# The pooled branch's small weight: multiplied into the branch weight instead of into the pooled differences

## What was changed

`wbd` (now transposed on the host, loaded as float32 into `wbf`, earlier in the plan) is scaled by the channels' pooling scale on VectorE into a bfloat16 `wbd` that has a place of its own. In the gate stage, once for every two column blocks, TensorE multiplies it with the two pooled slices of the branch weight, and ScalarE writes the product over them in their slot (`fold`); the fold stands in the plan ahead of the third gate of the first tile. The first branch product waits for it. The differences are written straight into `pa`, whose place was that of the first heads' q, and so wait for the scores that read it. The product `p2` on the differences, its eviction and its two buffers are gone.

```diff
--- before.py
+++ after.py
@@ -214,6 +214,7 @@
     negmask_bf = new("negmask_bf", [128, 128], BF16)
     cinv = new("cinv", [128, 32], F32)
     umat = new("umat", [128, 128], BF16)
+    wbd = new("wbd", [128, 2, 128], BF16)
 
     xt = [at("x", [128, 8, TT], F32, XR + 16384 * t) for t in range(NTT)]
     xr_ = Area(XR, 49152)
@@ -240,8 +241,7 @@
     aT = mr.put("aT", [128, 16 + S], F32)
     sA = mr.put("sA", [128, 528], F32)
     sB = mr.put("sB", [128, 528], F32)
-    dT = [mr.put("dT", [128, 512], BF16) for i in range(2)]
-    wbd = mr.put("wbd", [128, 2, 128], BF16)
+    wbf = mr.put("wbf", [128, 2, 128], F32)
     t16 = mr.put("t16", [128, 16], F32)
     onb = [mr.put("on", [128, 4, 2, 64], BF16) for i in range(2)]
     rcb = [mr.put("rc", [128, 2, 4], F32) for i in range(2)]
@@ -480,13 +480,8 @@
     def pooling(l):
         def one(fc, t):
             take(fb, ("p1", l, fc, t), s.acopy, (l, fc, t))
-            dtr.take((l, fc, t), s.pwbd, (l, fc, t))
-            return [[("p1", l, fc, t, 0)], [("p1", l, fc, t, 1)]], [[], [("psum", l, fc, t)], [], [], [("pdiff", l, fc, t)], [], [], [lambda: two(fc, t)]]
-
-        def two(fc, t):
-            take(fb, ("p2", l, fc, t), s.pacopy, (l, fc, t))
-            step("p2", l, fc, t)
-            ended[fb.last] = len(plan)
+            return [[("p1", l, fc, t, 0)], [("p1", l, fc, t, 1)]], [[], [("psum", l, fc, t)], [], [], [("pdiff", l, fc, t)]]
+
         return [(2, lambda fc=fc, t=t: one(fc, t)) for fc in range(2) for t in range(NTT)]
 
     def gelu(e):
@@ -724,12 +719,14 @@
             run_with(qkv(l, 0, 0, low4) + forget(l, 0), sides(mix_norm(0, 1, fb)))
             step("init", l, 1)
             step("gvw", l)
+            step("poolw", l)
             run_with(qkv(l, 1, 0, low4, "qk") + qkv(l, 0, 1, low4) + qkv(l, 1, 0, low4, "v") + forget(l, 1), sides(mix_norm(0, 2, fb)))
             run_with(qkv(l, 1, 1, low4) + qkv(l, 0, 2, low4) + forget(l, 2), sides(mix_norm(0, 3, fb)))
         else:
             run_with(qkv(l, 0, 0, low4) + forget(l, 0) + qkv(l, 1, 0, low4, "qk") + qkv(l, 0, 1, low4) + forget(l, 1), sides(mix_norm(l, 3, fb)))
             step("init", l, 1)
             step("gvw", l)
+            step("poolw", l)
             run_with(qkv(l, 1, 0, low4, "v") + qkv(l, 1, 1, low4) + qkv(l, 0, 2, low4) + forget(l, 2), [])
         step("mload", l)
         run_with(qkv(l, 1, 2, low4) + qkv(l, 0, 3, low4) + forget(l, 3), [])
@@ -743,7 +740,7 @@
         more = one_step("wf", l + 1) if l + 1 < n_layers else []
         pool_ = pooling(l)
         jobs = [rows(1) + allqkv(1, 3) + mem_norm(l, flow) + one_step("wcm", l) + one_step("init", l, 2)
-                + one_step("poolw", l) + both(allqkv(2), pool_[:3] + gate_v(l) + kvs(l)[:4]) + rows(2) + more
+                + one_step("wbds", l) + both(allqkv(2), pool_[:3] + gate_v(l) + kvs(l)[:4]) + rows(2) + more
                 + one_step("vrs", l), [],
                 pool_[3:5] + both(allqkv(3), pool_[5:]) + rows(3), both(kvs(l)[4:], gate_u(l) + mixes(l))]
         attention(l, flow, jobs)
@@ -753,6 +750,9 @@
             for t in range(NTT):
                 for br in range(3):
                     e = (l, j, t, br)
+                    if j % 2 == t == 0 and br == 2:
+                        take(every8, ("fold", l, j // 2), s.fold, (l, j // 2))
+                        step("fold", l, j // 2)
                     take(every8, ("gate",) + e, s.sig, e)
                     Txr.take(("gate",) + e, s.added if br == 1 else s.merged, (l, j, t))
                     step("gate", *e)
@@ -1037,13 +1037,14 @@
                     m = mm(ps[:, b, :], lhsT=w[:, dc, fc * 128:fc * 128 + 128], rhs=A[:, dc, cols(t)], start=dc == 0, stop=dc == 7)
                 if half == 1:
                     m.then_inc(s.ppool.sem, s.ppool.up((l, fc, t)))
-            elif k == "p2":
-                l, fc, t = st[1:]
+            elif k == "fold":
+                l, jp = st[1:]
                 b = freed(st)
-                e.wait_ge(s.wbd, l)
-                e.wait_ge(s.pooled, (l, fc, t))
-                mm(ps[:, b, :], lhsT=wbd[:, fc, :], rhs=dT[dtr.got[l, fc, t][0]][:, :], start=True,
-                   stop=True).then_inc(s.pwbd.sem, s.pwbd.up((l, fc, t)))
+                w = wsl[weights(("b", l, jp))]
+                e.wait_ge(s.wbds, l)
+                for fc in range(2):
+                    m = mm(ps[:, b, fc * 256:fc * 256 + 256], lhsT=wbd[:, fc, :], rhs=w[:, fc, :], start=True, stop=True)
+                m.then_inc(s.pfold.sem, s.pfold.up((l, jp)))
             elif k == "gv":
                 l, cp, half = st[1:]
                 b = freed(("gv", l, cp)) if half == 0 else bank["gv", l, cp][0]
@@ -1095,8 +1096,10 @@
                 b = freed(st)
                 w = wsl[weights(("b", l, j // 2))]
                 buf, k0, nk = ((pa, 0, 2), (ao, 2, 4), (sc, 6, 2))[br]
+                if br == 0:
+                    e.wait_ge(s.fold, (l, j // 2))
                 for kc in range(nk):
-                    e.wait_ge((s.pacopy, s.ao, s.mixed)[br], (l, kc, t))
+                    e.wait_ge((s.pooled, s.ao, s.mixed)[br], (l, kc, t))
                     m = mm(ps[:, b, :], lhsT=w[:, k0 + kc, j % 2 * 128:j % 2 * 128 + 128], rhs=buf[:, kc, cols(t)], start=kc == 0, stop=kc == nk - 1)
                 m.then_inc(s.branch.sem, s.branch.up((l, j, t, br)))
             elif k == "wo":
@@ -1262,12 +1265,11 @@
                     e.wait_ge(s.pooled, (l, 0, min(t + 1, 3)))
                 act(out=aT[:, 16 + t * TT:16 + t * TT + TT], in_=ps[:, bank["p1", l, fc, t][0], :], func=AF.Identity, scale=1.0,
                     bias=0.0).then_inc(s.acopy.sem, s.acopy.up((l, fc, t)))
-            elif k == "p2":
-                l, fc, t = st[1:]
-                e.wait_ge(s.pwbd, (l, fc, t))
-                e.wait_ge(s.vecs, 0)
-                act(out=pa[:, fc, cols(t)], in_=ps[:, bank[st][0], :], func=AF.Identity, scale=col(l * VPL + 32 + fc),
-                    bias=0.0).then_inc(s.pacopy.sem, s.pacopy.up((l, fc, t)))
+            elif k == "fold":
+                l, jp = st[1:]
+                e.wait_ge(s.pfold, (l, jp))
+                act(out=wsl[w_at["b", l, jp][0]][:, 0:2, :], in_=at3(ps[:, bank[st][0], :], 256), func=AF.Identity, scale=1.0,
+                    bias=0.0).then_inc(s.fold.sem, s.fold.up((l, jp)))
             elif k == "half":
                 u = st[1:]
                 e.wait_ge(s.pgate_v if u[0] == "gv" else s.pgate_u, u[1:])
@@ -1431,6 +1433,12 @@
                 l, hc, Qi = u = st[1:]
                 e.wait_ge(s.turned, u)
                 copy(ao[:, hc, cols(Qi)], ps[:, bank[st][0], :]).then_inc(s.ao.sem, s.ao.up(u))
+            elif k == "wbds":
+                l = st[1]
+                e.wait_ge(s.wbd, l)
+                for fc in range(2):
+                    a = ts(out=wbd[:, fc, :], in0=wbf[:, fc, :], scalar1=col(l * VPL + 32 + fc), scalar2=None, op0=ALU.mult, op1=ALU.bypass)
+                a.then_inc(s.wbds.sem, s.wbds.up(l))
             elif k == "psum":
                 l, fc, t = u = st[1:]
                 o, hh = 16 + t * TT, 14 if fc == 1 else 2
@@ -1445,7 +1453,8 @@
             elif k == "pdiff":
                 l, fc, t = u = st[1:]
                 o = 16 + t * TT
-                d_ = dT[freed(dtr.got[u])]
+                d_ = pa[:, fc, cols(t)]
+                e.wait_ge(s.score, (l, 0, t, 4 * t + 3))
                 e.wait_ge(s.pair2, u)
                 e.wait_ge(s.gpool, u + (3 if fc else 1,))
                 for p0, buf, win in ((0, sA, 8 if fc else 2), (64, sB, 16 if fc else 4)):
@@ -1623,7 +1632,7 @@
                     e.wait_ge(s.ff2, (l - 1, 3, 7, 3, 0))
                 alone(s.ginit, (l, "aT"))
                 h.memset(aT[:, 0:16], 0.0).then_inc(s.ginit.sem, s.ginit.up((l, "aT")))
-                h.dma_start(out=wbd[:, :, :], in_=pool_wbd[l]).then_inc(s.wbd.sem, s.wbd.up(l, 16))
+                h.dma_start(out=wbf[:, :, :], in_=pool_wbd[l]).then_inc(s.wbd.sem, s.wbd.up(l, 16))
             elif k == "nadd" and norm_of[st[1]][5][st[2]] == "pool":
                 n, j = st[1:]
                 tw = norm_of[n][4]
@@ -1815,7 +1824,7 @@
     pool_wbd = np.zeros((DEPTH, 128, 2, 128), np.float32)
     for g in range(4):
         gi = g % 2
-        pool_wbd[:, gi * 64:(gi + 1) * 64, g // 2, gi * 64:(gi + 1) * 64] = pw[:, g]
+        pool_wbd[:, gi * 64:(gi + 1) * 64, g // 2, gi * 64:(gi + 1) * 64] = pw[:, g].transpose(0, 2, 1)
     return {
         "w_qkv": np.ascontiguousarray(np.asarray(inp["w_in"], np.float32)[:, :, OFF_Q:OFF_F]
                                       .reshape(DEPTH, 8, 128, 3, 4, 128).transpose(0, 3, 4, 2, 1, 5)).reshape(DEPTH, 3, 4, 128, 1024),
```

(10 more changed lines are left out.)

## The program it belongs to

```python
def pool_mixer(a, w, scale):
    # group g: trailing mean over POOL_WINDOWS[g] = (2, 4, 8, 16) positions minus the token,
    # per-group linear map, per-channel scale
    ...
        outs.append((cg[:, 1:] - lo) / cnt - af[..., sl])
    d = jnp.stack(outs, axis=2).astype(a.dtype)  # (B,S,G,GD)
    y = jnp.einsum('bsgc,gcd->bsgd', d, w).reshape(B, S, POOL_WIDTH)
    return y * scale

def reference(...):
    for l in range(DEPTH):
        h = rmsnorm(x, norm_mix_g[l])
        proj = h @ w_in[l]
        a = proj[..., OFF_A:OFF_Q]
        ...
        gates = jax.nn.sigmoid(proj[..., OFF_G:] + b_gate[l])  # (B,S,3D)
        y_a = pool_mixer(a, pool_w[l], pool_scale[l]) @ w_branch_a[l]
        y_b = forgetting_attention(q, k, v, logf).reshape(B, S, FOX_WIDTH) @ w_branch_b[l]
        y_c = spatial_gating(zc, sgu_norm_g[l], sgu_w[l], sgu_b[l]) @ w_branch_c[l]
        merged = gates[..., :D] * y_a + gates[..., D:2 * D] * y_b + gates[..., 2 * D:] * y_c
        x = x + merged @ w_out[l]
        ...
```

## The kernel as it stood

| | before |
|---|---|
| median of 3 runs | 2375.28 us |
| the profiled execution's own time | 2375.82 us |
| its span (slowest core) | 2374.3 us |
| TensorE (PE) busy | 2290.2 us, 96% |
| weight loads (PEld) busy | 1145.7 us, 48% |
| VectorE (DVE) busy | 1188.0 us, 50% |
| ScalarE (ACT) busy | 932.4 us, 39% |
| GpSimd (POOL) busy | 280.1 us, 12% |
| granted TensorE clock, by core | 0.988 to 0.993 |
| share of TensorE in the chain that ended last | 88% |

### Its profile

The page is one execution under the profiler, slowest core; times in us unless marked ns, Lnnn a source line. Parts: engine busy times, 40 slices in busy tenths (PEclk is TensorE's granted clock), DMA queues, the critical chain, the costliest instruction groups (busy, mean ns, idle before and its releaser), DMA issues.

```text
span 2374.3 us, 39425 instructions; the slowest of 8 cores (2364.5 to 2374.3 us)
## 1 busy us (share of the span) xinstructions
PE 2290.2 (96%) x13948; PEld 1145.7 (48%) x13948; DVE 1188.0 (50%) x1877; ACT 932.4 (39%) x1422; POOL 280.1 (12%) x296
## 2 busy tenths in 40 slices
PE   7899999999999999999998989999999999999998
PEld 3575654445444444444455756444444444444444
DVE  5664454444457434344665545444445564334356
ACT  5586753234443121202347868222264430303024
POOL 3201200002000010000122021000020000100000
PEclk9999999999999999999999999999999999999998
DMA  8403453325500355231312306434363005732003
GB/s 193 72 4 44 55 134 36 36 36 89 89 1 1 48 66 65 36 45 40 116 39 31 42 12 73 116 43 47 48 107 36 1 1 63 86 42 33 1 19 125
DMA packets 168892, 128.93 MB, mean 54 GB/s; under 512 B 6272, under 2 KB 141824, under 8 KB 168704
## 3 DMA queue, kind: packets, MB, share of 16 engines
q0 software_dynamic: 139680, 80.92, 27.9%
q1 hardware_dynamic: 29024, 45.51, 6.0%
HBM read 190.14 MB, written 16.78 MB: 87 GB/s over the span
## 4 chain that ended last, share of the span: by engine, by line
PE 88%; DVE 4%; issue 3%; ACT 2%; POOL 2%; DMA 1%; SPq 0%; DVEq 0%; ACTq 0%; POOLq 0%
PE ps L1180 19%; PE ps L1168 18%; PE ps L1091 14%; PE ps L1155 5%; PE ps L1100 5%; PE ps L1108 5%; PE ps L1003 4%; PE ps L1136 3%; PE ps L973 3%; PE ps L1020 2%; PE ps L978 2%; DMA x<-xT 1%; PE ps L1082 1%; PE ps L1062 1%; PE ps L1053 1%
## 5 line engine op out<-in xcount | busy, mean ns | idle before, releaser
L1168 PE MATMUL ps<-A,wsl 128*128 128x512 bf16 x1792 | 389.7, 379 | 0.0
L1091 PE MATMUL ps<-A,wsl 128*128 128x512 bf16 x1536 | 343.6, 380 | 1.9 <-DVE T L1508 1.9
L1332 ACT ACTIVATE T<-ps 128x512 f32<-128x512 f32 x192 | 114.0, 596 | 582.6 <-PE ps L1168 574.3
L1180 PE MATMUL ps<-hid,wsl 128*128 128x512 bf16 x1536 | 332.5, 379 | 0.0
L1254 ACT ACTIVATE pb<-ps 128x1024 bf16<-128x1024 f32 (+1 forms) x320 | 278.3, 894 | 93.6 <-PE ps L1003 56.4
L1558 DVE TENSOR_TENSOR x<-ps,x 128x512 f32<-128x512 f32 (+2 forms) x272 | 178.7, 660 | 233.0 <-PE ps L1180 232.9
L1168 PEld LDWEIGHTS ps<-A,wsl 128*128 128x128 bf16 x1792 | 175.3, 98 | 211.2
L1091 PEld LDWEIGHTS ps<-A,wsl 128*128 128x128 bf16 x1536 | 150.6, 98 | 184.0 <-issue 4.3
L1180 PEld LDWEIGHTS ps<-hid,wsl 128*128 128x128 bf16 x1536 | 150.3, 98 | 181.2
L1552 DVE TENSOR_TENSOR hid<-T 128x512 bf16<-128x512 f32 x192 | 137.8, 719 | 198.5 <-ACT T L1332 198.5
L1519 DVE SCALAR_TENSOR_TENSOR T<-T,ps 128x512 f32<-128x512 f32 x128 | 85.0, 686 | 208.5 <-PE ps L1100 204.8
(11 more groups left out here) (154 smaller groups left out, 2730.6 us busy)
## 6 DMA issues: line engine op xcount, KB each, us to landing
wsl<-w_ff POOLq DMA_DIRECT2D x52, 512.0 KB, 6.7
x<-xT SPq DMA_DIRECT2D x64, 256.0 KB, 9.6
wsl<-w_in POOLq DMA_DIRECT2D x30, 512.0 KB, 8.8
wsl<-w_xkv POOLq DMA_DIRECT2D x16, 512.0 KB, 6.1
xsave<-x SPq DMA_DIRECT2D x32, 256.0 KB, 2.3
x<-xsave SPq DMA_DIRECT2D x32, 256.0 KB, 9.3
wsq<-w_qkv POOLq DMA_DIRECT2D x24, 256.0 KB, 6.3
wcr<-w_ff POOLq DMA_DIRECT2D x12, 512.0 KB, 12.3
```

The costliest lines, as they stand in the source:

```text
L1091: m = mm(ps[:, b, :], lhsT=w[:, dc, j % 2 * 128:j % 2 * 128 + 128], rhs=A[:, dc, cols(t)], start=dc == 0, stop=dc == 7)
L1168: m = mm(ps[:, b, :], lhsT=w[:, dc, jj * 128:jj * 128 + 128], rhs=A[:, dc, cols(t)], start=dc == 0, stop=dc == 7)
L1180: m = mm(ps[:, b, 0:tw], lhsT=w[:, kc, j % 2 * 128:j % 2 * 128 + 128], rhs=hid[:, kc, t * TT + c0:t * TT + c0 + tw], start=kc == 0, stop=k ...
```

## Measured

About level: a run takes 0.16% less time than it did.

| | before | after |
|---|---|---|
| median of 20 runs each | 2375.91 us | 2373.82 us |
| ratio after / before, 95% interval | | 0.9984 [0.9976, 0.9991] |
| span of the profiled execution, slowest core | 2374.3 us | 2370.5 us |
| spans of the eight cores | 2364.5 to 2374.3 us | 2361.9 to 2370.5 us |

By the ratio the change is worth 3.8 us (0.16%, interval 2.1 to 5.7 us). The time lies in the predicted range (2363 to 2377). The gain is about 1.5 us smaller than the 5.3 us forecast, and the interval doesn't separate the two.

The account below looks back on a forecast made before the run. TensorE was taken to bound the kernel, busy 2290.2 of 2374.3 us. From 2375.3 us, less 1.8 for products and 5 for waits, plus 1.5 for the fold's handover, came 2370 us, range 2363 to 2377.

Parts of the forecast that it names:

- the outcome within 0.2%: Whole kernel: the time after the change stays within 0.2% of the time before; chance 0.37.
- the larger gain: Whole kernel: the change makes it faster by over 0.2%; chance 0.50.
- The removed products, 3.5 us less the fold's 1.8: TensorE, attention blocks and gate stage: sixteen 512-column products go, eight pairs of 256 columns come; net 1.8 us gained.
- Of 8.4 us of waits at the removed product, 5 come home: Attention blocks: TensorE's waits for banks or differences at the pooled product vanish, some return elsewhere; 5 us gained.
- The fold's copy holds up the first branch product, 1.5 us: Gate stage: the copy follows the second gate's tanh, so the first branch product waits some 0.2 us, eight times.
- The branch weight is there in time as a rule: Gate stage: needed at about 379.9 us, issued at 373.33, landing 5.2 us later at 378.5; no wait as a rule.
- its strongest way to a slower kernel: Gate stage: weight lands 3 us later, six folds wait 1.6 us each, removed waits reappear elsewhere; about 2384 us.

## Looking back

### Why the prediction was right, and where its sum was not

The forecast was 2370 us, 5.3 us less than before; measured were 3.8 us less (ratio 0.9984), and 2.6 us (0.9989) when the same kernel ran again. That is inside the range of 2363 to 2377 us; but so wide a range would have held no change at all, and the outcome within 0.2% had been given 0.37, the larger gain 0.50. Terms of the sum were wrong on both sides and made up for one another in part, which is luck.

- *The removed products, 3.5 us less the fold's 1.8.* Right in size: sixteen products of 512 columns left TensorE, and the fold's pair of 256 columns took 0.22 us, eight times. With the fold left out of the changed kernel the time was 3.3 us below the kernel before. That is near 3.5 by chance in part: its waits among the attention blocks had also fallen by 3.6 us, and the clock took about as much.
- *Of 8.4 us of waits at the removed product, 5 come home.* This is the step that failed; on balance none came home. Most of these waits were TensorE waiting for VectorE, and VectorE had no less to do than before (busy 1190.9 us, before 1188.0). VectorE takes its program in order; in the third head pair it stands 3.36 us for GpSimd's window sums, with a q copy and the emptying of the accumulators behind it. TensorE, no longer held up at the pooled product, came to the accumulators about 3 us earlier and stood there 4.82 us in one piece, once a layer, and the waits of that kind rose from 3.4 to 15.9 us. Other waits went, so that among the attention blocks TensorE waited 3.7 us less in all (36.2 to 32.5 us, means of the eight cores). But the sum had no term for the clock: after each wait of 4.82 us, on all eight cores, the granted clock was 0.50, and the lost clock in that part (time multiplied by 1 minus the granted clock) rose from 8.7 to 13.4 us, and to 14.9 when run again. In time in which TensorE had work that is 3.3 us more, and 4.8 when run again: about what the waits had given.
- *The cause.* The main cause of the small gain is the order on VectorE, shown by changing it alone: with the pooled differences two places later in VectorE's program (and a window sum where it had to follow), and TensorE's, ScalarE's and GpSimd's order untouched, the wait fell to 2.45 us and the changed kernel became 9.3 us faster (2364.3 us). Among the attention blocks 3.1 us of that were shorter waits and 6.1 us were work that TensorE got through faster, with the lost clock down from 14.9 to 8.1 us. The same shift in the kernel before gave 2.6 us, with 4.1 us less of waits and no less lost clock (9.6 us, before 8.7): the clock's part was one that the change had brought about.
- *The fold's copy holds up the first branch product, 1.5 us.* Wrong: no such wait on any core. The copy took 0.59 us, not 0.69, followed the tanh directly, and ended at least 0.29 us before the weight load that reads it.
- *The branch weight is there in time as a rule.* Half right. On three cores the folds waited 0.5 us at most in all, on four 0.7 to 2.1, and on core 0 6.0 us, with a median landing of 6.8 us. The 5.2 us of the forecast were those of one core; others had up to 6.2 before, with 6.5 us to go. This was what the forecast had named as its strongest way to a slower kernel, six folds waiting 1.6 us each, at about two thirds of that price, on the core that ended last: there the gate stages took 9.2 us more than before, as much as its attention had gained (8.8). Without that wait another core would have ended last, 2.7 us earlier (2370.5 and 2367.8 us; estimate). With the fold left out altogether the time was only 0.7 us lower by the ratios (0.9986 and 0.9989), 2.1 by the medians, so the fold isn't the main cause.
- *What the forecast had no term for, besides the clock.* A wait of 1.9 us of the second layer's first gates for a bank, and one of 0.6 us in the cross attention, are in the kernel before and in the one without the fold, and not in the changed kernel. They pay for a part of the fold.

### What to carry to other kernels

A wait that disappears with the instruction that waited is a gain only if the engine waited for has less to do or is asked later; look at what stands next in that engine's program. An instruction that waits for a third engine should stand in an in-order program where that engine is surely done, above all ahead of work that gives banks back to TensorE: here two places later were worth more than twice the whole change. After a change that moves waits, add up the lost clock as well as the waits: here the waits fell and the clock took it back. And read the time to landing of a load as a spread over cores when a step is moved ahead of its first use, since the slowest core counts.

### What the runs showed that was not expected

A pooled product with its small waits (8.4 us, the longest 1.9) had kept TensorE in step with VectorE. Without it one wait of 4.82 us a layer came, and the lower clock stood behind it each time: the lost clock in attention over both layers rose from 8.7 us before to 13.4 us in the changed kernel and 14.9 when it ran again, and was 8.1 us with the differences later (means of eight cores, waiting included). Not all of that was lost behind the long wait, and why the clock also fell less elsewhere with the differences later is open. The Trainium skill's page "TensorE: Matmul & The Clock Gate", section "What's actually happening", has the two levels of 1.2 and 2.4 GHz; the granted 0.50 and 1.00 in neighbouring stretches agree. And a step that takes one more bank of a ring can be paid for by waits that it moves elsewhere: the fold added 0.9 us of products to each gate stage, and leaving it out gave back only 0.7 us by the ratios, 2.1 by the medians.
